# Expert selection in 16-bit floats, with its units reordered and the gate spreading over 31 groups

**Trace summary.** One profiled execution on the slowest core, in us unless ns is written; L12 is line 12 of the kernel. 1 busy time (PEld: TensorE's weight loads), 2 busy tenths in 40 slices (PEclk: granted clock), 3 DMA queues, 4 the chain that ended last, 5 costly groups with the idle time before them and its releaser, 6 DMA issues. The chain is left out here.

```text
span 2389.0 us, 31848 instructions
## 1 busy us (share of the span) xinstructions
PE 2210.3 (93%) x12601; PEld 1969.3 (82%) x12601; DVE 1737.7 (73%) x2926; ACT 919.4 (38%) x1203; POOL 625.7 (26%) x353
## 2 busy tenths in 40 slices
PE   5999888989998999899999899999999897799997
PEld 2888676766798998899999799999999675576775
DVE  7555667773689999999986777888777646756543
ACT  4222234333232332466663233333333433566333
POOL 0000032321346776533333333333331000000000
PEclk8999989999999999999999999999999998899999
DMA  7567400012236776799999999999996222111222
GB/s 256 203 229 237 172 23 1 1 71 69 90 105 222 236 247 212 281 348 357 366 369 376 346 355 348 361 352 353 355 353 240 81 80 79 53 54 62 78 90 71
DMA packets 178100, 488.69 MB, mean 205 GB/s; under 512 B 13696, under 2 KB 80384, under 8 KB 166432
## 3 DMA queue, kind: packets, MB, share of 16 engines
q1 hardware_dynamic: 141088, 352.43, 43.2%
q0 software_dynamic: 36864, 134.23, 14.6%
HBM read 432.08 MB, written 52.43 MB: 203 GB/s over the span
## 5 line engine op out<-in xcount | busy, mean ns | idle before, releaser
L1070 PE MATMUL ps<-h_high,u_high 128*128 128x384 f32 (+1 forms) x1216 | 430.0, 354 | 30.8 <-POOL u_low L1283 23.5
L1072 PE MATMUL ps<-h_high,u_low 128*128 128x384 f32 (+1 forms) x1216 | 422.0, 347 | 0.0
L1071 PE MATMUL ps<-h_low,u_high 128*128 128x384 f32 (+1 forms) x1216 | 421.6, 347 | 0.0
L1070 PE MATMUL ps<-w_high,v_high 128*128 128x384 f32 x1024 | 344.0, 336 | 11.4 <-DVE w_low L1700 11.4
L1071 PE MATMUL ps<-w_low,v_high 128*128 128x384 f32 x1024 | 343.2, 335 | 0.0
L1072 PE MATMUL ps<-w_high,v_low 128*128 128x384 f32 x1024 | 343.2, 335 | 0.0
L1070 PEld LDWEIGHTS ps<-h_high,u_high 128*128 128x128 f32 x1216 | 231.5, 190 | 45.9 <-POOL u_low L1283 26.2
L1433 ACT ACTIVATE v_high<-v_raw 128x2048 fp32r<-128x2048 f32 x64 | 122.6, 1916 | 347.0 <-PE ps L1072 347.0
L1070 PE MATMUL ps<-h_high,w_high 128*128 128x512 f32 x560 | 226.6, 405 | 21.1 <-DVE w_low L346 6.3
L1072 PEld LDWEIGHTS ps<-h_high,u_low 128*128 128x128 f32 x1216 | 231.3, 190 | 8.0
L1071 PEld LDWEIGHTS ps<-h_low,u_high 128*128 128x128 f32 x1216 | 231.9, 191 | 7.0
(11 more groups left out here) (429 smaller groups left out, 4269.4 us busy)
## 6 DMA issues: line engine op xcount, KB each, us to landing
v_raw<-in_peer_v SPq DMA_DIRECT2D x64, 1024.0 KB, 6.4
w_raw<-in_w SPq DMA_DIRECT2D x99, 512.0 KB, 3.5
u_first<-in_uT SPq DMA_DIRECT2D x32, 1024.0 KB, 6.4
u_second<-in_uT SPq DMA_DIRECT2D x32, 1024.0 KB, 6.1
xT<-in_late_w SPq DMA_DIRECT2D x56, 512.0 KB, 4.5
gelu_up<-gelu SPq DMA_DIRECT2D x128, 192.0 KB, 7.1
gates<-gates_sb SPq DMA_DIRECT2D x12, 2048.0 KB, 12.4
weighted<-gelu_up SPq DMA_DIRECT2D x64, 384.0 KB, 6.6
```

Source lines behind the costliest of these rows:

```text
L1070: pe.matmul(out, wh, mh, start=start, stop=False)
L1071: pe.matmul(out, wh, ml, start=False, stop=False)
L1072: return pe.matmul(out, wl, mh, start=False, stop=stop)
```

**Starting point.**

| what | value |
|---|---|
| median of 3 runs | 2381.23 us (2378.99 to 2387.44) |
| the profiled execution's own time | 2390.81 us |
| its span in the profile | 2389.0 us |
| TensorE matmul busy | 2210.3 us (93%) |
| VectorE busy | 1737.7 us (73%) |
| GpSimd busy | 625.7 us (26%) |
| mean granted TensorE clock | 0.97 |

**Reference program.**

```python
def peer_ffn(h, wq, sub_keys, u, v):
    ...
    def block(t):
        q = (t @ wq).reshape(PEER_BLOCK, PEER_HEADS, 2, PEER_DQ // 2)
        s = jnp.einsum('tpcd,pckd->tpck', q, sub_keys).astype(jnp.float32)
        s1, i1 = lax.top_k(s[:, :, 0], PEER_TOPK)
        s2, i2 = lax.top_k(s[:, :, 1], PEER_TOPK)
        cand = (s1[..., :, None] + s2[..., None, :]).reshape(PEER_BLOCK, PEER_HEADS, PEER_TOPK * PEER_TOPK)
        cidx = (i1[..., :, None] * PEER_NKEYS + i2[..., None, :]).reshape(PEER_BLOCK, PEER_HEADS, PEER_TOPK * PEER_TOPK)
        top, pos = lax.top_k(cand, PEER_TOPK)
        idx = jnp.take_along_axis(cidx, pos, axis=-1)
        g = jax.nn.softmax(top, axis=-1)
        a = jax.nn.gelu(jnp.einsum('tpkd,td->tpk', u[idx], t).astype(jnp.float32), approximate=False)
        return jnp.einsum('tpk,tpkd->td', (g * a).astype(t.dtype), v[idx])
```

**Change tried.** In select, the cast of the key indices, the shift and the mask on positions become tensor_tensor operations against a constant tile broadcast, with 16-bit results; the comparison, the multiplication and the reduction that turn positions into key numbers are one operation each on 16-bit tiles instead of two on 32-bit ones. The units are taken in the order of UNIT_ORDER: heads of the own tile and of a second tile alternate while the query projection is still running, and unit steps are denser. The turn moves from group 43 to 37; spreading starts at group 38 instead of 44, and its 48 batches are spread over 31 groups instead of 24, so VectorE, not GpSimd, makes u_low from group 38 on. A batch builds its one-hot matrices in two operations of twice the size instead of four, with selT laid out by batch. The gathers of the peer_u rows follow the new steps (36, 70 and 22 in three stretches instead of 44, 62 and 22).

```diff
-TURN_AT = 43
-SPREAD_AT = 44
+TURN_AT = 37
+SPREAD_AT = 38
+SPREAD_G = 31
+EARLY, MIDDLE = 36, 70
+UNIT_ORDER = [(0, 0), (0, 1), (1, 0), (1, 1), (2, 0), (3, 0), (2, 1), (3, 1)] + [(c, t) for t in (2, 3) for c in range(4)]
+OWN_LAST = UNIT_ORDER.index((3, 0))
 def unit_step(u):
-    return OUT_G + 2 + 2 * u if u < 4 else OUT_G + 10 + 9 * (u - 4) // 4
+    return OUT_G + (2, 3, 4, 5, 6, 8)[u] if u < 6 else OUT_G + 9 + 11 * (u - 6) // 5
 def pick_step(n):
-    if n < 44:
-        return PICK_AT + (SPREAD_AT - PICK_AT) * n // 44
-    if n < 106:
-        return SPREAD_AT + BATCHES // EXPERT_TILES * (n - 44) // 62
-    return GROUPS - 8 + 8 * (n - 106) // 22
+    if n < EARLY:
+        return PICK_AT + (SPREAD_AT - PICK_AT) * n // EARLY
+    if n < EARLY + MIDDLE:
+        return SPREAD_AT + SPREAD_G * (n - EARLY) // MIDDLE
+    return GROUPS - 7 + 7 * (n - EARLY - MIDDLE) // (PICKS - EARLY - MIDDLE)
+def batch_place(m):
+    return SPREAD_AT * EXPERT_TILES + m * SPREAD_G * EXPERT_TILES // BATCHES
...
-            pick = sb("peer_pick", [P, 2, UP * TOPK, TOPK], where=rest)
+            pick = sb("peer_pick", [P, UH * TOPK, TOPK], F16, where=rest)
...
-            selT = sb("selT", [P, 2 + GATE_PARTS, DENSE], F16, where=spread)
+            selT = sb("selT", [P, BATCHES, 2 + GATE_PARTS, BATCH], F16, where=spread)
...
         def batches_at(g, j):
-            m = GE * (g - SPREAD_AT) + j
-            return [m] if 0 <= m < BATCHES else []
+            return [m for m in range(BATCHES) if batch_place(m) == GE * g + j]
...
-                while written < BLOCKS and g >= SPREAD_AT + PER_BLOCK * (written + 1) // GE + 3:
+                while written < BLOCKS and g >= batch_place(PER_BLOCK * (written + 1) - 1) // GE + 4:
...
-                dve.tensor_copy(indf[:], ind[:])
+                dve.tensor_tensor(indf[:].rearrange("p i h a -> p h i a"),
+                                  ind[:].rearrange("p (h i) a -> p h i a", i=2),
+                                  cuts[:, 2:3].unsqueeze(2).unsqueeze(3).to_broadcast([P, UP, 2, TOPK]), ALU.add)
...
-                dve.tensor_scalar(half[:, 0, :], pos[:], 4, None, ALU.logical_shift_right)
-                link(dve.tensor_scalar(half[:, 1, :], pos[:], TOPK - 1, None, ALU.bitwise_and))
-                for i in range(2):
-                    last = dve.tensor_tensor(pick[:, i], half[:, i, :].unsqueeze(2).to_broadcast([P, UP * TOPK, TOPK]),
-                                             io16[:].unsqueeze(1).to_broadcast([P, UP * TOPK, TOPK]), ALU.is_equal)
-                link(last)
-                for i in range(2):
-                    p4 = pick[:, i].rearrange("p (h c) a -> p h c a", h=UP)
-                    last = dve.tensor_tensor(p4, p4, indf[:, i::2, :].unsqueeze(2).to_broadcast([P, UP, TOPK, TOPK]),
-                                             ALU.mult)
-                link(last)
-                for i in range(2):
-                    last = dve.tensor_reduce(sel[:, tt, i, c * UP * TOPK:(c + 1) * UP * TOPK], pick[:, i], AX.X, ALU.add)
-                link(last)
+                dve.tensor_tensor(half[:, 0, :], pos[:], cuts[:, 0:1].to_broadcast([P, UP * TOPK]), ALU.logical_shift_right)
+                link(dve.tensor_tensor(half[:, 1, :], pos[:], cuts[:, 1:2].to_broadcast([P, UP * TOPK]), ALU.bitwise_and))
+                link(dve.tensor_tensor(halff[:], half[:].rearrange("p i n -> p (i n)"),
+                                       cuts[:, 2:3].to_broadcast([P, UH * TOPK]), ALU.add))
+                link(dve.tensor_tensor(pick[:], halff[:].unsqueeze(2).to_broadcast([P, UH * TOPK, TOPK]),
+                                       io16[:].unsqueeze(1).to_broadcast([P, UH * TOPK, TOPK]), ALU.is_equal))
+                p4 = pick[:].rearrange("p (h c) a -> p h c a", h=UH)
+                link(dve.tensor_tensor(p4, p4, indf[:].rearrange("p i h a -> p (i h) a").unsqueeze(2)
+                                       .to_broadcast([P, UH, TOPK, TOPK]), ALU.mult))
+                link(dve.tensor_reduce(sel[:, tt, 0:2, c * UP * TOPK:(c + 1) * UP * TOPK],
+                                       pick[:].rearrange("p (i n) a -> p i n a", i=2), AX.X, ALU.add))
...
-                for i in range(2):
-                    last = dve.tensor_tensor(ones_of[:, m % 2, i], iota[:].unsqueeze(1).to_broadcast(size), of[i], ALU.is_equal)
-                link(last)
-                for part in range(GATE_PARTS):
-                    last = dve.tensor_tensor(gated[:, m % 2, part], ones_of[:, m % 2, 0], of[2 + part], ALU.mult)
-                last.then_inc(built, 1)
+                size = [P, 2, BATCH // 2, P, 2]
+                of = selT[:, m].rearrange("p x (n t) -> p (x n) t", t=2).unsqueeze(2)
+                link(dve.tensor_tensor(ones_of[:, m % 2].rearrange("p i n a t -> p (i n) a t"),
+                                       iota[:].unsqueeze(1).to_broadcast([P, BATCH, P, 2]),
+                                       of[:, 0:BATCH].to_broadcast([P, BATCH, P, 2]), ALU.is_equal))
+                dve.tensor_tensor(gated[:, m % 2], ones_of[:, m % 2, 0].unsqueeze(1).to_broadcast(size),
+                                  of[:, BATCH:2 * BATCH].to_broadcast([P, BATCH, P, 2])
+                                  .rearrange("p (x n) a t -> p x n a t", x=2), ALU.mult).then_inc(built, 1)
...
-                    if u == per_tile - 1:
+                    if u == OWN_LAST:
                         shift(slice(SELF, TT), 1)
-                    if u == per_tile:
+                    if u == OWN_LAST + 1:
                         row_numbers()
```

More of the change, by code:

```diff
@@ L1123, in phase_peer @@
             cand = sb("peer_cand", [P, UP, TOPK * TOPK], where=rest)
-            pick = sb("peer_pick", [P, 2, UP * TOPK, TOPK], where=rest)
+            pick = sb("peer_pick", [P, UH * TOPK, TOPK], F16, where=rest)
             top = sb("peer_top", [P, TT, PH, TOPK], where=rest)
             val = sb("peer_val", [P, UH, TOPK], where=rest)
-            ind, indf = sb("peer_ind", [P, UH, TOPK], U32, where=rest), sb("peer_indf", [P, UH, TOPK], where=rest)
+            ind, indf = sb("peer_ind", [P, UH, TOPK], U32, where=rest), sb("peer_indf", [P, 2, UP, TOPK], F16, where=rest)
             pos, half = sb("peer_pos", [P, UP * TOPK], U32, where=rest), sb("peer_half", [P, 2, UP * TOPK], U32, where=rest)
-            small, io16 = sb("peer_small", [P, 2, TT, PH], where=rest), sb("io16", [P, TOPK], I32, where=rest)
+            halff = sb("peer_halff", [P, UH * TOPK], F16, where=rest)
+            small, io16 = sb("peer_small", [P, 2, TT, PH], where=rest), sb("io16", [P, TOPK], F16, where=rest)
+            io16_int, cuts = sb("io16_int", [P, TOPK], I32, where=rest), sb("peer_cuts", [P, 3], U32, where=rest)
             rest.close()
@@ L1175, in phase_peer @@
         order = [SELF] + [tt for tt in range(TT) if tt != SELF]
-        per_tile = HH // UH
         units_at = {g: [u for u in range(UNITS) if unit_step(u) == g] for g in range(GROUPS)}
@@ L1192, in unit_of @@
         def unit_of(u):
-            return u % per_tile, order[u // per_tile]
+            c, t = UNIT_ORDER[u]
+            return c, order[t]
         def batches_at(g, j):
-            m = GE * (g - SPREAD_AT) + j
-            return [m] if 0 <= m < BATCHES else []
+            return [m for m in range(BATCHES) if batch_place(m) == GE * g + j]
         def gate_banks(m):
@@ L1261, in _ @@
         def _(pool):
-            pool.iota(io16[:], pattern=[[1, TOPK]], base=0, channel_multiplier=0).then_inc(io_ready, 1)
+            pool.iota(io16_int[:], pattern=[[1, TOPK]], base=0, channel_multiplier=0).then_inc(io_ready, 1)
             pool.iota(io_int[:], pattern=[[1, P]], base=0, channel_multiplier=0).then_inc(io_ready, 1)
-            pool.wait_ge(io_ready, 2)
+            pool.memset(cuts[:, 0:1], 4).then_inc(io_ready, 1)
+            pool.memset(cuts[:, 1:2], TOPK - 1).then_inc(io_ready, 1)
+            pool.memset(cuts[:, 2:3], 0).then_inc(io_ready, 1)
+            pool.wait_ge(io_ready, 5)
+            pool.tensor_copy(io16[:], io16_int[:]).then_inc(io_ready, 1)
             pool.tensor_copy(iota[:], io_int[:].unsqueeze(2).to_broadcast([P, P, 2])).then_inc(io_ready, 1)
@@ L1480, in _ @@
                         act.wait_ge(turned, tt + 1)
-                        act.activation(selT[:, 0:2, tt * P:(tt + 1) * P],
-                                       ps[:, 4 + tt, 0:2 * P].rearrange("p (i t) -> p i t", t=P), ACT.Copy)
+                        per = P // BATCH
+                        act.activation(selT[:, tt * per:(tt + 1) * per, 0:2, :].rearrange("p b i t -> p i b t"),
+                                       ps[:, 4 + tt, 0:2 * P].rearrange("p (i b t) -> p i b t", i=2, t=BATCH), ACT.Copy)
                         act.activation(gateT[:, tt * P:(tt + 1) * P], ps[:, 4 + tt, 2 * P:3 * P],
@@ L1578, in _ @@
             h_lows(KT - 1)
-            dve.wait_ge(io_ready, 3)
+            dve.wait_ge(io_ready, 7)
             def select(u):
@@ L1667, in gate_parts @@
```

(16 more changed lines are left out.)

**Forecast.** The prediction took TensorE as the resource to keep fed, stopped by GpSimd's u_low: 23.5 us waited, plus 3 of lowered clock, less 10 left standing, plus 5 from spreading, about 21 us saved; 2360 us, range 2344 to 2380.

**After the run.** New time over old: 1.0039, so close to no change.

| | median | runs |
|---|---|---|
| before | 2383.48 us | 5 (2378.99 to 2388.70) |
| changed | 2393.77 us | 5 (2392.15 to 2395.58) |

The ratio is 1.0039, 95% interval 1.0023 to 1.0055: the change makes the kernel 0.39%, about 9 us, slower.

A forecast was written before the change was run, and what follows sets the result against it.

The forecast's parts named there:

- the path from VectorE to TensorE: Before the turn: TensorE waits 23.5 us for u_low; GpSimd's gathers wait for ring slots VectorE's dots free, behind the selection.
- the sum: Whole kernel: 23.5 us waited, plus 3 of lowered clock, less 10 of waits left standing, plus 5 from spreading: about 21 us.
- The way that I named for the other side: Compressed selection leaves VectorE behind; first gathers and turn wait, uncovered advance costs more than won: about 2395 us; slower 0.09.
- the 50 us advance: Selection must end six groups, about 50 us of TensorE time, earlier, so VectorE stays nearly full there.
- the saving in the selection: In select on VectorE: 33 us saved on cast and first shift as tensor_tensor, 16 us on the 16-bit multiply.
- a net 35 us less on VectorE: VectorE: 33 and 16 us saved in the selection, against 14 us added by six more u_low moved from GpSimd.
- The spreading term: Spreading stage, VectorE at 47.98 of 50 us: batches thinned over 31 groups give back perhaps 5 us.

**Why the prediction was wrong.**

**The main cause: the new order of the units.** It alone, on the kernel before, makes the kernel 0.87% slower (2404.68 us, interval 0.74 to 1.01%); the 16-bit selection alone makes it 0.54% faster (2373.05 us, interval 0.39 to 0.69%); the whole change is 0.39% slower. Two units of a second tile now stand ahead of the last unit of the own tile (the 128 tokens whose expert rows are gathered) in VectorE's queue. VectorE reaches the first softmax shift 24.5 us after the end of TensorE's group 12, not 10.6 us; ScalarE, which takes its work in program order, waits 12.5 us for it at group 14 instead of 3.1 us; its next high parts, GpSimd's low parts and TensorE follow. From the end of group 12 to that of group 16 it takes 45.2 us in place of 35.1 us, 55.3 us with the order alone. The row numbers of the own tile, for which GpSimd's first gather waits, are ready 9.2 us later with the change, 19.5 us later with the order alone and 5.5 us earlier with the 16-bit selection alone; group 17, the first behind gathers, ends 8.7 us later, 19.1 us later and 6.5 us earlier.

**The step that failed first: the path from VectorE to TensorE was half read.** The prediction had TensorE waiting 23.5 us for GpSimd's u_low (the low part of the weights), GpSimd waiting for ring slots that VectorE's dots free, and all but 10 us of these waits going away with a shorter selection. After the change 25.3 us stand, and the granted clock from 700 to 750 us fell from 0.90 to 0.83. The largest of the waits before, 7.24 us, came not from the ring but from the first gather, which waited 10.76 us for the row numbers. I had not asked in which order ScalarE and GpSimd come to need the own tile, and gave the reordering no term in the sum, as if the query projection (groups 4 to 11) had free room for two more units. VectorE's idle time before the units, in which it waits for ScalarE's copies of the scores, falls only from 38.2 to 24.3 us, 13.9 us, while the two foreign units ahead of the own tile's last one take 18.5 and 14.1 us. The way that I named for the other side, about 2395 us, came near the measured 2393.77 us, but in part by luck: the first gathers did wait, as it said, though for the new order and not because the turn was moved ahead. The selection ended 227 us after group 12 in place of 275 us, so most of the 50 us advance was covered, and with turn and spreading back at their old groups the kernel was still not faster than before (2388.70 us, ratio 1.0018).

**The second: the saving in the selection was mis-sized.** I had seen that the long cast and shift (1137 and 1439 ns on 64 and 32 elements) are mostly waiting, but took the waiting for something that goes away when they are written as tensor_tensor, and expected 33 us from that, and 16 us from the 16-bit multiply. Cast and shift fell from 41.2 to 33.3 us, 7.9 us in place of 33; the multiply fell from 34.0 to 19.6 us, 14.4 us in place of 16. All changed operations together fell from 119.2 to 102.9 us, 16.3 us in place of 49. The long ones wait for GpSimd, in the kernel before and in the changed one alike (first lines GpSimd, second lines VectorE):

```profile
692.14 4.62 POOL L1283 TENSOR_TENSOR u_low<-u_first,u_high 128x2048 fp32r<-128x2048 f32 x1 [5.47 <-ACT u_high L1427]
```

```profile
692.82 3.97 DVE L1619 TENSOR_SCALAR peer_half<-peer_pos 128x32 uint32<-128x32 uint32 x1
```

```profile
715.88 4.50 POOL L1297 TENSOR_TENSOR u_low<-u_first,u_high 128x2048 fp32r<-128x2048 f32 x1 [13.44 <-ACT u_high L1441]
```

```profile
716.60 3.87 DVE L1614 TENSOR_TENSOR peer_indf<-peer_ind,peer_cuts 128x64 f16<-128x64 uint32 x1
```

692.14 + 4.62 is 696.76 us, 692.82 + 3.97 is 696.79 us: the shift ends when u_low ends. In the changed kernel the tensor_tensor that replaced the cast ends at 720.47 us, u_low at 720.38 us. From 600 to 1000 us the kernel before has 22 VectorE operations that last over 0.7 us longer than the shortest of their line and shape, 69.4 us in all, and the changed one 19 with 51.5 us; every one of them runs across the end of a u_low and ends at most 1.1 us after it. The Trainium skill ("SBUF — State Buffer", Who interferes with whom) says that GpSimd and VectorE share a port pair as an exclusive lock, taken by copies and scalar operations in their two-port modes, and by operations with two SBUF inputs while GpSimd reads SBUF. These traces agree. The Trainium skill says in the same section that a reduction never contends on Trainium2. In the kernel before no reduction ran inside a u_low; with the 16-bit selection alone two did, and took 1220 and 1222 ns, where all 16 took 1219 to 1222 ns.

Compared by their shortest instances, which hold no wait, the rewritten operations need 3.95 us per unit against 4.61 us: 0.66 us times 16 is 10.5 us. The multiply halved (691 ns for 1024 elements against two times 683 ns for 512), the comparison and the reduction gained a tenth (1224 against two times 677 ns, 1219 against two times 674). The Trainium skill ("VectorE: DVE Perf Modes", What auto-detection actually checks, and The perf-mode tier table) says that the packed 16-bit mode wants every operand at step one, and that a reduction has one speed. The trace agrees: the comparison, which broadcasts its position along the innermost dimension, and the reduction stay at 1224 and 1219 ns, the multiply takes 691 ns.

**Less work on VectorE did not help as counted.** With 59 us of index searches left out of the other tiles' units, the changed kernel took 2387.64 us, 6 us less, and the kernel before with the same left out 2373.89 us, 11 us less. In the changed kernel most of the relief came back as waits behind u_low (62.3 us against 23.8 us, from the row numbers to the end of the selection). The prediction counted a net 35 us less on VectorE; by these runs that would have been worth far less than 35 us of the kernel's time even if the count had been right.

**The spreading term was wrong, and small.** I expected 5 us from thinning the batches, which build the one-hot matrices of the gates, over 31 groups instead of 24, because VectorE was busy 47.98 of 50 us there. It fell to 39.15 us and nothing came of it: groups 44 to 67 took 10.76 us each before, groups 38 to 68 take 10.24 us; over the 8.28 us that 48 matmuls take undisturbed (50 us for 290) that is 24 times 2.48, 60 us, against 31 times 1.96, 61 us. Most of the cost is TensorE's own 768 matmuls for the gates, which take 43.0 us before and 43.1 us after, from the start of each to the start of the next. With turn and spreading back at their old groups the changed kernel took 2388.70 us, so the advance gained nothing.

**What was tested on the cause, and what stays open.** With the own tile's units first again the early stage (end of group 12 to end of group 16) takes 36.0 us, but the kernel takes 2404.69 us, since twelve units then crowd into the groups before the earlier turn (16 to 75 takes 604.9 us, not 587.2). With the first exponential and the first gathers two groups later the early stage takes 35.1 us, but the kernel takes 2409.43 us: GpSimd fills its ring of five row buffers, then waits 18.18 us for the first dot, and TensorE 15.15 us for GpSimd. With the order alone and the gathers four groups later the early stage is as short as before, and a third of the loss is won back (2398.50 us). So the wait on ScalarE is where the order's cost shows first; moving the first gathers did not take it away, for VectorE was then late with the first dots, which start 79.1 us after the end of group 12 instead of 62.1 us. That the loss grows is read from the trace, not tested by itself: the later start also puts the same gathers into fewer groups, and a longer ring was not tried. The batches merged into two operations of twice the size were not run alone. Of the 16-bit selection's 0.54%, some 13 us, the traces place 6.5 us, at the first gather; the rest stays open.

**What to carry to other kernels.**

Before reordering work on one engine, list the instructions on other in-order engines that wait for it, by program position: what stands ahead of the first of these can be on the path, however much idle time the engine has elsewhere. An operation whose mean is many times its shortest instance is probably waiting; look in the trace for what ends with it before pricing a rewrite, and price the rewrite by shortest instances. Thinning work over more steps relieves the engine that is full, but pays only where that engine, not the one fed by it, sets the pace.

**What the runs showed of the hardware.**

VectorE and GpSimd ran in turn, not side by side, whenever a two-input, cast or scalar operation of VectorE met a u_low of 4.6 us: one that came to a running u_low ended at most 1.1 us after it (22 such waits in the kernel before, 69.4 us), and a u_low that came while a multiply ran lasted 5.14 us. Max, find-index and match-replace operations ran through a u_low at their usual 0.28 us (128 elements) and 0.41 to 0.42 us (256). In the changed kernel work taken off VectorE was then mostly (38.5 of 44 us) exchanged for such waits. After 7.48 us of idleness TensorE's next matmul of 384 columns shows 0.69 us in place of 0.33, and the granted clock of the stretch from 700 to 750 us, a mean over its two levels of 1.2 and 2.4 GHz, is 0.83 of full speed; in a stretch with idle gaps of 15.15 and 6.44 us it was 0.80.
